# Weight casts behind other steps of the search, branch weights behind the last mask transposes, and a new order of the units

### Which function is being tuned?

```python
z = x @ w_in                                   # b_gate c_gate u | q k v | qi ki wi | gate_A gate_B
y_a = b_gate * causal_depthwise_conv(c_gate * u, conv_w)
ki = layer_norm(ki, ...)
score = sum_h wi[t,h] * relu(qi[t,h] . ki[s])  # causal
sel = top_k(score, 256)                        # per query
y_b = softmax(q . k[sel] / 8) @ v[sel]         # 8 heads of 64, 2 key/value heads
g = sigmoid(gates)
mix = (g[0] * (y_a @ P_a) + g[1] * (y_b @ P_b)) @ w_o
h = layer_norm(ALPHA * x + mix)
x = layer_norm(ALPHA * h + relu(h @ w_up) ** 2 @ w_down)   # w_up 1024 x 4096, w_down 4096 x 1024
```

### What was edited?

It moves the 30 casts behind other events (the last 16, all of `w_up`, followed matmuls of the convolution and now follow steps of the search and of the indexer); lets the load of `w_p` wait for the transposes of the last two masks as well; lets the three casting loads of `w_down` follow one merge matmul unit each; changes the planner's figures for `mk`; and has new `LEAD` and `NUDGE`, so that the order on every engine is another.

```diff
 PRE = [(name, i) for name, ns in (("w_o", range(4)), ("w_dn", range(6, 16)), ("w_up", range(16))) for i in ns]
+PRE_AFTER = [("pool", ("bis", 3, it)) for it in (0, 2, 4, 6)] + [("pool", ("bis", i, it)) for i in (4, 5) for it in (1, 4, 7)]
+PRE_AFTER += [("pool", ("bis", 2 * p + t, it)) for p in range(3, 7) for it, t in ((1, 0), (4, 1), (6, 0), (8, 1))]
+PRE_AFTER += [("pe", ("ixb", 7, kc, 3)) for kc in range(3)] + [("pool", ("bis", 15, 0))]
 def pre_after(n):
-    if n < 4:
-        return "pool", ("bis", 3, n)
-    if n < 14:
-        return "pool", ("bis", n, 5)
-    return "pe", ("cc", (n - 14) // 4, (n - 14) % 4)
+    return PRE_AFTER[n]
...
 def wdn_after(q):
     if q < 3:
-        return [("ixb", 7, 3, 3)]
+        return [("ixb", 7, 3, 3), ("pp", 0, q)]
...
-        part("sp", 0.6, [("dve", ("mask", i))] + free, lag=2.5, mb=0.033 * (i + 1))
+        part("sp", 0.6, [("dve", ("mask", i))] + free, lag=2.2, mb=0.042 * (i + 1))
...
-        part("pool", 1.1, all_on("dve", masks_all()), lag=2.0, mb=2.7)
+        part("pool", 1.1, all_on("dve", masks_all()) + all_on("sp", [("mk", 14), ("mk", 15)]), lag=2.0, mb=2.7)
...
-LEAD = {'bis': -1336, 'cb': -1296, 'cc': -971, ...
+LEAD = {'bis': -735, 'cb': -1081, 'cc': -1013, ...
...
-NUDGE = {('at', 0, 0): 6040, ('at', 0, 1): 3430, ...
+NUDGE = {('at', 0, 0): 5322, ('at', 0, 1): 5187, ...
...
         elif u == ("load", "w_p"):
             p.wait_ge(*dve.all(masks_all()))
+            for i in (14, 15):
+                p.wait_ge(*k.mk_in[i % 2].at(("in", i)))
             for s in range(2):
                 load(k.w_p[s], k.w_br_d[s].rearrange("p (h c n) -> p h c n", h=2, c=4), k.p_in)
```

More of the change, by code:

```diff
@@ L572 @@
 AFTER_PAIRS = (("attention", (1,)), ("gates", ()), ("convolution", ()))
-LEAD = {'bis': -1336, 'cb': -1296, 'cc': -971, 'const': 311, 'cu': 65, 'cw': -2259, 'dn': -1004, 'down': 1078, 'dw': 1116, 'ga': 878, 'gb': -1115, 'gl': 2324, 'gs': 3830, 'gw': 519, 'hT': 503, 'hr': 981, 'ixa': 330, 'ixb': -301, 'ixe': 1924, 'k': -1034, 'ki': 811, 'kit': 1773, 'kn': 341, 'l2': -731, 'l3': 1033, 'lh': -769, 'ln': 702, 'lq': -4, 'lqi': -6, 'mask': -437, 'mk': 1341, 'nb': -524, 'pp': -1, 'pre': 4376, 'pv': -671, 'q': 403, 'qi': 1182, 'range': -2782, 'rl': 406, 'sc': -108, 'up': -9, 'v': 170, 'warm': 2148, 'wdn': -361, 'wo': -50, 'wup': -1183, 'xr': -890, 'ym': -2000}
+LEAD = {'bis': -735, 'cb': -1081, 'cc': -1013, 'const': -109, 'cu': -430, 'cw': -3666, 'dn': 2993, 'down': 271, 'dw': -13, 'ga': 1329, 'gb': -1937, 'gl': 4632, 'gs': 3821, 'gw': 1579, 'hT': -240, 'hr': 2257, 'ixa': 1350, 'ixb': 84, 'ixe': 2278, 'k': -917, 'ki': 673, 'kit': 2758, 'kn': 1842, 'l2': -697, 'l3': -581, 'lh': 1798, 'ln': 2600, 'lq': -4, 'lqi': -6, 'mask': -903, 'mk': 984, 'nb': 1320, 'pp': -211, 'pre': 2474, 'pv': -20, 'q': 291, 'qi': 1296, 'range': -2960, 'rl': 636, 'sc': 359, 'up': 32, 'v': 65, 'warm': 478, 'wdn': -3072, 'wo': 156, 'wup': 807, 'xr': 1886, 'ym': -2282}
@@ L574 @@
 SAME_SHAPE = 0
 SWITCH_US = 0.12
-NUDGE = {('at', 0, 0): 6040, ('at', 0, 1): 3430, ('at', 0, 2): 2215, ('at', 0, 3): 1048, ('at', 1, 0): -2928, ('at', 1, 1): -3952, ('at', 1, 2): -2370, ('at', 1, 3): -5003, ('at', 2, 0): 2075, ('at', 2, 1): 5460, ('at', 2, 2): 1170, ('at', 2, 3): 210, ('at', 3, 0): 1061, ('at', 3, 1): 4361, ('at', 3, 2): 347, ('at', 3, 3): -655, ('c', 0): -5584, ('c', 1): 161, ('c', 2): -965, ('c', 3): 64, ('g', 0): 31, ('g', 1): -1597, ('g', 2): -2132, ('g', 3): -2149, ('g', 4): -122, ('g', 5): 11, ('g', 6): -214, ('g', 7): -756, ('ix', 1): 6074, ('ix', 2): 7457, ('ix', 3): 3263, ('ix', 4): -330, ('ix', 5): 3911, ('ix', 6): 2901, ('ix', 7): -189, ('kp', 0): 3147, ('kp', 1): 1438, ('kp', 2): 859, ('kp', 3): 71, ('pp', 0): -1950, ('pp', 1): 167, ('pp', 2): -997, ('pp', 3): 6, ('qp', 0): 1976, ('qp', 1): 215, ('qp', 2): -247, ('qp', 3): -5372, ('vp', 0): 5946, ('vp', 1): -333, ('vp', 2): -36, ('vp', 3): -1655, ('wo', 0): -5, ('wo', 1): 16, ('wo', 2): -21, ('wo', 3): -2}
+NUDGE = {('at', 0, 0): 5322, ('at', 0, 1): 5187, ('at', 0, 2): 4035, ('at', 0, 3): 3461, ('at', 1, 0): -3929, ('at', 1, 1): -4781, ('at', 1, 2): -5392, ('at', 1, 3): -4167, ('at', 2, 0): -2238, ('at', 2, 1): 8811, ('at', 2, 2): 2283, ('at', 2, 3): -961, ('at', 3, 0): -912, ('at', 3, 1): 3791, ('at', 3, 2): 2522, ('at', 3, 3): 852, ('c', 0): -6369, ('c', 1): -385, ('c', 2): -4672, ('c', 3): 421, ('g', 0): 1642, ('g', 1): -5297, ('g', 2): -3818, ('g', 3): -4664, ('g', 4): -1637, ('g', 5): 1036, ('g', 6): -5272, ('g', 7): -2502, ('ix', 1): 4972, ('ix', 2): 5676, ('ix', 3): 2867, ('ix', 4): -833, ('ix', 5): 1841, ('ix', 6): 4725, ('ix', 7): -704, ('kp', 0): 560, ('kp', 1): 2020, ('kp', 2): 746, ('kp', 3): 56, ('pp', 0): -1217, ('pp', 1): -482, ('pp', 2): 1541, ('pp', 3): 1782, ('qp', 0): 2252, ('qp', 1): -129, ('qp', 2): -819, ('qp', 3): -6576, ('vp', 0): 3912, ('vp', 1): -527, ('vp', 2): -61, ('vp', 3): -2487, ('wo', 0): 3268, ('wo', 1): 1381, ('wo', 2): 895, ('wo', 3): -159}
```

### What did one profiled run look like?

The page is one execution under the profiler, slowest core; times in us unless marked ns, Lnnn a source line. Parts: engine busy times, 40 slices in busy tenths (PEclk is TensorE's granted clock), DMA queues, the critical chain, the costliest instruction groups (busy, mean ns, idle before and its releaser), DMA issues.

```text
span 1104.0 us, 20375 instructions; the slowest of 8 cores (1083.6 to 1104.0 us)
## 1 busy us (share of the span) xinstructions
PE 1033.4 (94%) x6557; PEld 457.4 (41%) x6674; DVE 676.6 (61%) x1196; ACT 500.3 (45%) x693; POOL 339.6 (31%) x793
## 2 busy tenths in 40 slices
PE   8999899999989889679998999999999999999997
PEld 3445333433333334233343444444444444444443
DVE  1678879887878988568968765644224422442243
ACT  1768768788968855464522553501320032003200
POOL 6375555554502540004437543511001100110011
PEclk9999999999999989899999999999999999999999
DMA  9842586856856399897486855752442154215011
GB/s 143 139 62 32 81 164 165 169 132 162 169 111 119 58 101 88 103 163 281 155 308 206 286 194 206 258 175 82 153 153 76 58 172 153 74 61 172 1 58 39
DMA packets 51943, 151.28 MB, mean 137 GB/s; under 512 B 21664, under 2 KB 21920, under 8 KB 45728
## 3 DMA queue, kind: packets, MB, share of 16 engines
q1 hardware_dynamic: 44544, 114.70, 32.5%
q0 software_dynamic: 7296, 35.28, 23.0%
HBM read 147.32 MB, written 49.28 MB: 178 GB/s over the span
## 4 chain that ended last, share of the span: by engine, by line
PE 76%; issue 6%; DMA 5%; DVE 5%; POOL 4%; ACT 2%; another core or an unknown queue 1%; DVEq 0%; POOLq 0%; ACTq 0%; SPq 0%
PE psum L877 39%; PE psum L1037 20%; PE psum L1011 4%; PE psum L977 4%; PE psum L961 3%; PE psum L932 2%; PE psum L949 2%; DMA w_q<-w_q 1%; DMA sgr<-g_scr 1%; DMA w_cv<-w_cv 1%; DMA maskT<-junk 1%; ACT ptile L1103 1%; POOL tk L1504 1%; DMA w_o<-w_o_b 1%
## 5 line engine op out<-in xcount | busy, mean ns | idle before, releaser
L877 PE MATMUL psum<-mT,wup 128*128 128x512 bf16 x1000 | 222.0, 379 | 1.7 <-ACT rt L1154 0.4
L1037 PE MATMUL psum<-w_dn,upT 128*128 128x512 bf16 x1004 | 220.6, 379 | 1.1
L1154 ACT ACTIVATE rt<-psum 128x512 bf16<-128x512 f32 x128 | 76.3, 597 | 248.0 <-PE psum L877 243.0
L1103 ACT ACTIVATE ptile<-psum 128x1024 bf16<-128x1024 f32 (+3 forms) x160 | 136.3, 893 | 74.9 <-PE psum L961 74.5
L1037 PEld LDWEIGHTS psum<-w_dn,upT 128*128 128x128 bf16 x1024 | 100.2, 98 | 120.6
L877 PEld LDWEIGHTS psum<-mT,wup 128*128 128x128 bf16 x1024 | 99.8, 98 | 119.5 <-issue 0.6
L1420 DVE TENSOR_TENSOR upT<-rt 128x512 bf16<-128x512 bf16 x128 | 58.7, 463 | 136.2 <-ACT rt L1154 135.9
L1457 POOL TENSOR_SCALAR mv<-mv 128x1 f32<-128x1 f32 (+1 forms) x36 | 16.0, 445 | 382.5 <-DVE mv L1172 382.3
L1309 DVE TENSOR_SCALAR_CACHE_REDUCE junk<-score,tk 128x512 bf16<-128x512 f32 (+6 forms) x70 | 107.8, 1540 | 22.5 <-POOL tk L1500 11.0
L1180 DVE SCALAR_TENSOR_TENSOR xr<-xr,psum 128x512 f32<-128x512 f32 x64 | 43.7, 682 | 124.7 <-PE psum L1037 116.2
L1330 DVE TENSOR_TENSOR ptile<-ptile,maskT 128x1024 bf16<-128x1024 bf16 (+3 forms) x160 | 102.4, 675 | 27.9 <-ACT ptile L1103 17.6
(11 more groups left out here) (112 smaller groups left out, 1261.6 us busy)
## 6 DMA issues: line engine op xcount, KB each, us to landing
wup<-w_up_b SPq DMA_DIRECT2D x32, 1024.0 KB, 5.1
g_scr<-sgs SPq DMA_DIRECT2D x32, 512.0 KB, 5.2
sgr<-g_scr SPq DMA_DIRECT2D x32, 512.0 KB, 5.3
w_up_b<-w_up POOLq DMA_DIRECT2D x16, 512.0 KB, 7.3
xr<-x SPq DMA_DIRECT2D x16, 512.0 KB, 5.3
h_scr<-nn SPq DMA_DIRECT2D x16, 512.0 KB, 5.2
xr<-h_scr SPq DMA_DIRECT2D x16, 512.0 KB, 3.4
out<-nn SPq DMA_DIRECT2D x32, 256.0 KB, 2.8
```

Source lines behind the costliest of these rows:

```text
L877: i = nc.tensor.matmul(p, w(c), x[:, c, :], start=(c == 0), stop=(c == n - 1))
L1037: i = nc.tensor.matmul(b.f32, k.upT[f][:, t * 128:(t + 1) * 128], k.w_dn[f // 4][:, f % 4, half * 512:(half + 1) * 512], start=(f == 0), s ...
L1103: nc.scalar.activation(out=k.ptile[:, a % RING, :, 0:n], in_=ps.both(u + (0,), n), func=AF.Exp, scale=0.125).then_inc(*done.on(("exp", m, ...
L1154: nc.scalar.activation(out=k.rt[n % 3], in_=ps.of(u).f32, func=AF.Relu).then_inc(*done.on(u))
```

### How fast was the old version?

| | |
|---|---|
| time, median of 3 (lowest to highest) | 1102.75 us (1096.8 to 1107.84) |
| profiled execution | 1105.06 us, span 1104.0 us, granted clock 0.987 on its slowest core |
| TensorE busy | 1033.4 us (94%) |
| VectorE, ScalarE, GpSimd busy | 61%, 45%, 31% |
| moved by the core's DMA engines | 151.28 MB, mean 137 GB/s |
| chain that ended last, TensorE's share | 76% |

### What was predicted before the run?

TensorE was taken to bound nearly the whole span. Some 12 us from the first hole with its clock and 3 us from the second, less some 3 us given back, made 12 us less: 1091 us, range 1079 to 1103.

### Faster or slower?

The kernel now needs 2.8% more time.

The changed kernel takes 1129.98 us (median of 5, 1127.44 to 1282.59) against 1099.02 us before: ratio 1.0276, 95% interval 1.0236 to 1.0315. It is slower by 31 us. The highest time is one disturbed run, and such runs count in no ratio here and in no median that they would shift.

What follows compares the result with a forecast made beforehand.

Steps and rivals of the forecast that it cites:

- a hole at 450 to 500 us: TensorE idling at the last mask's transpose and a merge's gate load: some 12 us and 3 us to be won.
- The forecast of 12 us less: Whole kernel: net gain after what the search and the later w_p give back, so 1091 us.
- 5 us for slow matmuls: 450 to 500 us: matmuls at a low clock, estimated as busy time times the clock's missing share, about 5 us.
- some 3 us for its additional casts: Search: more casts may delay mask transposes and gate weights, and w_p lands later; some 3 us given back together.
- The sum: 450 to 500 us, less the search's price: some 12 us and 3 us won, some 3 us given back, net 12 less.
- starved search pairs and late merges: Before 400 us, eight more casts starve TensorE; w_p delays merges: 1108 us. Chance of slower by over 1%: 0.09.
- The rival: Search and merges: new order and casts starve TensorE, w_p delays merges, holes only move; 1108 us, no separate chance given.

### Why was the prediction wrong?

The main cause of the slowdown is that the change puts more of the casts' traffic (1 MB of float32 each) into the search, where gates' stores and mask transposes use the DMA engines too: by 350 us it has issued 29 of the 30 casts, the kernel before 18. With the 30 casts moved alone, in the old order of everything else, the kernel took 1135.34 us against 1099.32, 36 us more; the whole change took 31 us more. The new order is a second cause, and the 31 us can't be shared out between the two, since their prices do not add. With the old casts the new order took 1119.17 us, some 20 more than the kernel before (9 to 33 by its interval), and the moved casts then add some 11 (1129.98). With the moved casts the order seems to help: the same casts and loads in the old order took 1136.56 us, though the intervals overlap.

- **That a hole at 450 to 500 us was worth some 15 us.** This is the step that failed first. The forecast of 12 us less stood on it. The prediction took it from the profile of the slowest core, where the last mask transpose landed after 55.2 us and TensorE worked for only 34.5 of 50 us. On the seven other cores that transpose landed within 9.3 to 30.3 us, and TensorE worked for 45.9 to 48.8 us. The kernel with only the loads of `w_p` and `w_down` put later took 1100.22 against 1099.32 us (ratio 1.0003, 0.9971 to 1.0035). The mechanism was right: with the change, the transposes land in 3.7 us and that stretch is full. What it is worth was taken from one core in one execution: over the mean of the cores, TensorE's idle time and missing clock from 400 to 500 us fell from 10.7 to 8.4 us. (Its 5 us for slow matmuls is also 4.2 by its own rule, busy time times the missing share; that decides nothing.)
- **That the search gives back some 3 us for its additional casts.** The direction was right and the term was more than ten times too small: 36 us when the casts alone move. Twelve of the 16 `w_up` casts fell on pairs 3 to 6 of the search, where the DMA engines had a busy share of 0.76 from 150 to 250 us already; it rose from 0.66 to 0.89 from 250 to 350 us. A mask transpose then took 10.49 and 12.29 us on the chain, and a store of gates 24.41 us. These hold ScalarE, which has to wait for the transposed buffer before the next search and for the gate buffer before the next gate: 11.5 us for one store, 11.1 us for transposes, against 0 and 1.3 us in the kernel before. TensorE waits in turn, 7.6 us at one time for ScalarE's gates. The sum had no such chain in it.
- **That the way to a slower kernel would be starved search pairs and late merges, at 1108 us.** The place was right and the time 22 us too low. It spoke of a starving by casts on GpSimd's queue; the instructions are the small part. With 30 tiny casts added at the new places, and the real ones left where they were, the kernel took 1104.38 against 1099.35 us, ratio 1.0045. What the casts carry is the large one: with the casts of `w_up` alone moved (1144.47 us), the longest transfer of gates took 35.2 to 39.6 us to land on each of the eight cores, and at most 14.9 us in the kernel before. The rival's late merges are there as well, but the later load of `w_p` makes few of them: between 500 and 700 us, where the merges stand, the changed kernel loses 18.7 us of TensorE's time (idle or by the clock, mean of the cores) instead of 12.5; with the loads alone put later it was 13.6, with the new order and the old casts 18.1.
- **That the new order could be left out of the sum.** The new ranks had no price of their own; they stood only in the rival. With the new order and new loads and the old casts the kernel took 1119.17 us (ratio 1.0191, 1.0083 to 1.0300). With seven eighths of the casts' traffic taken away, TensorE's idle time and missing clock up to 350 us were still 14.2 us more in the new order than in the old one. In the changed kernel the masks of a pair come far apart (252.63 and 277.55, 313.75 and 345.53 us, where the kernel before has 248.46 and 250.83, 295.55 and 302.94), and the last mask comes at 422.32 instead of 405.79 us. Whether this spacing makes the 14 us was not tried and stays open. Most of it is no wait for these transfers: with the new order and the old casts, ScalarE waited for gates' stores and transposes at most 5.5 us on any core.
- **The clock was counted on one side only.** The prediction took slow matmuls as time to be won back. The new holes bring their own: up to 350 us, 11.8 us are lost to a granted clock below full against 2.2 us before (mean of the eight cores). From 100 to 150 us, for instance, TensorE on the slowest core worked 41.89 us instead of 46.07, and its mean clock was 0.93 of the 2.4 GHz instead of 1.00.

### What carries over to other kernels?

Before a hole in the profile of the slowest core is priced, look at the same stretch on the other cores: what one core alone shows may be gone in the next execution, as here. When background transfers are moved, read the DMA share and the latency-bound transfers (buffers that return by a store, a transpose between two steps) in the stretch that receives them, for these set most of the price here, and not the issue instructions. And ranks that were searched in a model are a change of their own: measure them with the rest held still, and in both settings of the rest, since here they cost some 20 us with the old casts and none that shows with the new ones.

### What did the runs show of the hardware?

A transfer of SyncE's queue beside casts of GpSimd's queue can land many times later than most of its kind: gates' transfers between 130 and 350 us had a median of 4.9 us and at most 12.2 with the casts left in place and tiny ones added, and a median of 6.5 and at most 39.6 with the `w_up` casts moved there. I had expected a few microseconds. The same program also differs much from core to core in one execution: one transpose took 55.2 us on one core, and the slower one of the same pair at most 15.9 us on six of the others. And loads of `w_up` whose pieces are 1 KB (the same ones read eight times) instead of 8 KB landed in 12.2 us (median) instead of 5.1 for the same 1024 KB; with such loads, and the casts in their old places, the kernel was slower by a ratio of 1.0444, more than with all casts moved (1.0311).
